# Attention: the maxima of a strip's four parts are brought together by a mask and one constant product

## The chip, the cores and the metric

One core of a Trainium2 chip runs the kernel. The time is device microseconds of one execution; the numbers of before are the median of three runs. All tiles are fp32. TensorE multiplies, VectorE reduces and transposes 32x32 blocks, ScalarE does the exponentials, SyncE (SP) issues the DMAs.

## The reference

Two layers of an encoder over 512 prompt tokens and 2048 sample tokens. Each layer projects the input, runs three head groups (a recurrence, attention, a gated mixer), and projects back. The change is in the attention, six heads, each with 96 features in queries and keys and 64 in values:

```python
s = jnp.einsum('bqhd,bkhd->bhqk', q_blk, kf) * scale     # scale = 96 ** -0.5
p = jax.nn.softmax(s, axis=-1)
return jnp.einsum('bhqk,bkhd->bqhd', p, v)
```

For every query the softmax needs one number to subtract from its scores, the same for all keys.

## The kernel before

`mla_attention` (line 1803) is one stage per layer. A tile of scores has its 128 partitions in four parts of 32. All four parts hold the same 32 queries, and each part another quarter of the keys: the scores' products write 32 partitions each. So one query's maximum is spread over four partitions, p, p+32, p+64 and p+96.

The work runs in steps m, 204 a layer: a head has 17 slots (one for the prompt, 16 tiles of 128 sample queries), two column tiles a slot. A column tile is two PSUM banks, 1024 columns. In a sample step it holds 2 strips of 32 queries with 512 keys a part; in the head's two prompt steps it holds 8 strips with 128 keys a part. `units_of(m)` is that 2 or 8. Three pairs of banks take turns; bank 6 collects the outputs, bank 7 (`BANK_F`) the small products. Four sample tiles (8 steps) or the prompt (2 steps) are a group, with its own sums and output.

Each engine runs its own list over m, and semaphores join them:

- TensorE (lines 1959 to 2045), step m: `scores(m)` (line 1979), the wait for the bias of m-2, `fold_sums` for a finished group (line 1993), `turn_max(m-1)` (line 2000), `weigh` (line 2027, two blocks of keys times probabilities, of a group finished at least three steps ago), `spread_max(m-1)` (line 2010). An fp32 product is two passes, so it shows as two weight loads and two matmuls.
- VectorE (2076 to 2133), step m: `cross_maxima(m-1)` (line 2091), `invert_sums` (2097), `maxima(m)` (2086), `flip(m-2)`, the 32x32 transpose of the probabilities (2108), `normalise` of a group (2115 and 2120).
- ScalarE (2048 to 2073): the copy of a finished group's output (2071), then for m-2 the copy of the bias from PSUM with the factor -SCALE (2054) and the exponentials with their sums (2061), one a strip.
- SP (1890 to 1956) loads queries, keys, values and the constants `fold` (line 1922).

How a strip's maxima come together: `maxima` gives each partition its own maximum in `mx`. `turn_max` multiplies with slices of the identity, which puts the four parts of `mx` side by side on partitions 0 to 31. `cross_maxima` takes the maximum of the four into `mr`. `spread_max` copies it back onto all four parts by four products, and ScalarE negates and scales it into `nb`, the bias of the exponentials. `fold` is a 128x32 matrix that has a one where the partition's number modulo 32 is the column: with it as weights, a product adds the four parts.

Of the kernel before, what the change touches and what calls it, by code (L numbers as in the profile page):

```python
# [27 lines left out]
P = 128  # L28
# [26 lines left out]

R_ADAB, R_QKW, R_LNW, R_LNB, R_ALL = np.cumsum([0, 3 * D, 2 * DQK, CW, CW]).tolist()

K_ID, K_BD, K_MA, K_KX, K_BX, K_RST, K_HS, K_HT, K_Q, K_ALL = np.cumsum(
    [0, 128, 128, 512, 4 * CH, SUB, 512, BA * (32 * (BA - 1) + HA), P, SUB]).tolist()


def slot_of(kind, parity):
# [33 lines left out]
@contextmanager  # L96
def stage(nc, names):

    with ExitStack() as ctx:
        sems = [ctx.enter_context(nc.semaphore(f"{n}_{next(STAGES)}")) for n in names.split()]  # L100
        with nc.Block() as block:
            yield (block, *sems)
        for s in sems:
            nc.sync.sem_clear(s)
        nc.all_engine_barrier()
# [1697 lines left out]
def mla_attention(l, late, late_in, qk, odd_out, tile0, tile0_in, last_head_sent, nc, d, ps, kc, col, amod, eps, ident):  # L1803
# [10 lines left out]
    NCH = 2 * NS  # L1814
    BANK_O, BANK_F = 6, 7
    QH, QB = G // 2, G // 2 // SUB
    F_SUM, F_TURN, F_SPREAD = 0, QB, QB + 8 * NPART
    LAST_IN_WO = HB - 2 + HB % 2
    QUAD, STORES = 2 * SUB, 4 * GROUPS

# [4 lines left out]
    def units_of(m):  # L1825

        return 2 * TPG if slots[m // 2][1] == 0 else 2
# [15 lines left out]
    def summed_in(m):  # L1843
        return [g for g, i in due[m] if final_pair((g, i))] if 0 <= m < len(due) else []
# [14 lines left out]
    with ExitStack() as ctx:  # L1859
        def sb(name, shape):  # L1860
            return ctx.enter_context(nc.sbuf_tensor(f"att{l}_" + name, shape, F32))
# [8 lines left out]
        oT = sb("oT", [P, 2, QH])  # L1870
        tT = sb("tT", [P, QH])
        mx = sb("mx", [P, 2, 2 * TPG])
        mr = sb("mr", [P, 2, 2 * TPG])
        nb = sb("nb", [P, 2, 2 * TPG])
        sums = sb("sums", [P, 2, GROUPS, TPG, NPART])
        rec = sb("rec", [P, 2, QB])
# [6 lines left out]
        def banks_of(m):  # L1883
            return 2 * (m % 3)

        with stage(nc, "in0 in1 first_in second_in v_in0 v_in1 scored maxed max_turned crossed spread negated exps flipped summed o_out folded inverted normed sent0 sent1 zeroed fold_in chain") as (
                block, in0, in1, first_in, second_in, v_in0, v_in1, scored, maxed, max_turned, crossed, spread, negated, exps, flipped, summed, o_out, folded, inverted, normed, sent0, sent1, zeroed, fold_in, chain):
            arrived, v_in, sent = (in0, in1), (v_in0, v_in1), (sent0, sent1)

            @block.sync  # L1890
            def _(sp):
# [3 lines left out]
                def load_keys(h, c0, c1, sem):  # L1895
                    sp.dma_start(heads_in[h % 2][0:DQK, K0 + c0:K0 + c1], d["qkt"][(HB + h) * DQK:(HB + h + 1) * DQK, c0:c1]).then_inc(sem, 16)
# [19 lines left out]

                load_queries(0, 0, T0, first_in)
                load_keys(0, 0, T0, first_in)
                load_keys(0, T0, T, second_in)
                load_queries(0, T0, T0 + G, second_in)  # L1920
                load_queries(0, T0 + G, T, arrived[0])
                sp.dma_start(fold[:, :], d["consts"][:, K_Q:K_ALL]).then_inc(fold_in, 16)
                load_v(0)
                load_queries(1, 0, T, arrived[1])
                load_keys(1, 0, T, arrived[1])
# [33 lines left out]
            def _(pe):  # L1959
# [22 lines left out]
                def fold_sums(g):  # L1982

                    h, k = divmod(g, GROUPS)
                    if g == 0:
                        pe.wait_ge(fold_in, 16)
                    pe.wait_ge(exps, last_chunk[g] + 1)
                    if g:
                        pe.wait_ge(inverted, g)
                    for e in range(2):  # L1990
                        for x in range(2):
                            r = QUAD * e + SUB * x
                            last = pe.matmul(ps[r:r + SUB, BANK_F, F_SUM:F_SUM + QB], fold[:, 0:SUB], sums[:, h % 2, k, 2 * e:2 * e + 2, :].rearrange("p j u -> p (j u)"), start=True, stop=True)
                    last.then_inc(folded, 1)

                def turn_max(m):
                    pe.wait_ge(maxed, m + 1)
                    n = units_of(m)
                    for c in range(NPART):
                        last = pe.matmul(ps[0:SUB, BANK_F, F_TURN + n * c:F_TURN + n * (c + 1)], ident[:, SUB * c:SUB * (c + 1)], mx[:, m % 2, 0:n], start=True, stop=True)  # L2000
                    last.then_inc(max_turned, 1)

                def spread_max(m, inverted_by_now):

                    pe.wait_ge(crossed, m + 1)
                    if inverted_by_now:
                        pe.wait_ge(inverted, inverted_by_now)
                    n, at_ = units_of(m), F_SPREAD + 8 * (m % 2)
                    for c in range(NPART):
                        last = pe.matmul(ps[SUB * c:SUB * (c + 1), BANK_F, at_:at_ + n], ident[:, 0:SUB], mr[:, m % 2, 0:n], start=True, stop=True)  # L2010
                    last.then_inc(spread, 1)

                def weigh(g, i):
                    h, k = divmod(g, GROUPS)
# [14 lines left out]
                    if final_pair((g, i)):  # L2029
                        last.then_inc(summed, 1)  # L2030

                pe.wait_ge(zeroed, 4)
                for m in range(len(due) + 2):
                    if m < NCH:
                        scores(m)
                    if 2 <= m <= NCH + 1:
                        pe.wait_ge(negated, m - 1)
                    for g in folds[m]:
                        fold_sums(g)
                    if 1 <= m <= NCH:  # L2040
                        turn_max(m - 1)
                    for u in due[m] if m < len(due) else []:
                        weigh(*u)
                    if 1 <= m <= NCH:
                        spread_max(m - 1, folded_by[m])

            @block.scalar
            def _(a):
                def exponentials(m):
                    h, s = slots[m // 2]  # L2050
                    k, n, b0 = group_of(m) % GROUPS, units_of(m), banks_of(m)
                    at_ = F_SPREAD + 8 * (m % 2)
                    a.wait_ge(spread, m + 1)
                    a.activation(nb[:, m % 2, 0:n], ps[:, BANK_F, at_:at_ + n], ACT.Copy, scale=-SCALE).then_inc(negated, 1)  # L2054
                    if m >= 4:
                        a.wait_ge(flipped, m - 3)
                    a.wait_ge(negated, m + 1)
                    w = 2 * G // n
                    for i in range(n):
                        j, u = (2 * (m % 2) + i // NPART, i % NPART) if s == 0 else ((s - 1) % TPG, 2 * (m % 2) + i)  # L2060
                        last = a.activation(pr[:, m % 4, w * i:w * (i + 1)], ps[:, b0 + w * i // G, w * i % G:w * i % G + w], ACT.Exp,  # L2061
                                            bias=nb[:, m % 2, i:i + 1], scale=SCALE, accum_out=sums[:, h % 2, k, j, u:u + 1])
                    last.then_inc(exps, 1)

                a.wait_ge(zeroed, 4)
                for m in range(2, len(due) + 2):
                    for g in summed_in(m - 1):
                        a.wait_ge(summed, g + 1)
                        if g >= 2:
                            a.wait_ge(normed, g - 1)  # L2070
                        a.activation(oT[:, g % 2, :], ps[:, BANK_O, 0:QH], ACT.Copy).then_inc(o_out, 1)
                    if m - 2 < NCH:
                        exponentials(m - 2)

            @block.vector
            def _(v):
                ch = Chain(v, chain)
                for b in range(2):
                    v.memset(sums[:, b, :, :, :], 0.0).then_inc(zeroed, 1)
                v.memset(mr[:, :, :], 0.0).then_inc(zeroed, 1)  # L2080
                v.memset(mx[:, :, :], 0.0).then_inc(zeroed, 1)

                def maxima(m):
# [1 line left out]
                    v.wait_ge(scored, m + 1)  # L2085
                    v.tensor_reduce(mx[:, m % 2, 0:n], ps[:, b0:b0 + 2, :].rearrange("p b (u k) -> p (b u) k", u=n // 2), AX.X, ALU.max).then_inc(maxed, 1)  # L2086

                def cross_maxima(m):
                    n = units_of(m)
                    v.wait_ge(max_turned, m + 1)  # L2090
                    v.tensor_reduce(mr[0:SUB, m % 2, 0:n], ps[0:SUB, BANK_F, F_TURN:F_TURN + n * NPART].rearrange("p (c n) -> p n c", n=n), AX.X, ALU.max).then_inc(crossed, 1)  # L2091

                def invert_sums(g):
                    if g >= 2:
# [15 lines left out]
                def normalise(g):  # L2110
# [6 lines left out]
                    if h >= 2 and k == 0:  # L2117
# [2 lines left out]
                    v.tensor_tensor(outs[h % 2][:, TPG * k:TPG * (k + 1), :].rearrange("p n c -> p (n c)").rearrange("p (b c) -> p b c", c=SUB),  # L2120
                                    tT[:, :].rearrange("p (b c) -> p b c", c=SUB), rec[:, g % 2, :].unsqueeze(2).to_broadcast([P, QB, SUB]), ALU.mult).then_inc(normed, 1)

                for m in range(len(due) + 2):
                    if 1 <= m <= NCH:
                        cross_maxima(m - 1)
                    for g in folds[m]:
                        invert_sums(g)
                    if m < NCH:
                        maxima(m)
                    if 2 <= m < NCH + 2:  # L2130
                        flip(m - 2)
                    for g in summed_in(m - 2):
                        normalise(g)

# [289 lines left out]
def shape_constants():  # L2424
# [4 lines left out]
    k[:, K_ID:K_ID + P] = a == b  # L2429
    k[:, K_BD:K_BD + P] = chunk  # L2430
    k[:, K_Q:K_Q + SUB] = a % SUB == np.arange(SUB)[None, :]
    half, j, i = a // CH, a % CH, np.arange(CH)[None, :]
    same = j // SUB == i // SUB
    for s in range(2):
# [70 lines left out]
```

## Time and profile before

| | before |
|---|---|
| median of 3 runs | 4988.72 us (4988.69 to 5009.5) |
| the profiled execution | 4992.56 us |
| its span, first to last instruction | 4990.8 us |
| granted TensorE clock, mean of the span | 0.976 |
| TensorE matmuls, 54972 | 4711.4 us, 94% |
| VectorE, 4928 | 3235.3 us, 65% |
| ScalarE, 4646 | 2039.0 us, 41% |
| the two attention stages | from 1526 to 2163 us and from 4020 to 4655 us |

Busy times are of one execution, the profiled one; the time of that execution is the span and a little around it. A group of instructions in the profile has its line, its engine, what it writes and reads, its shapes, its count, the busy time and mean duration of one, and the idle time of the engine ahead of it with the instruction that ended it.

### The profile page before, as it was taken

How to read it: one execution, taken by the hardware profiler on the slowest of the kernel's cores; microseconds unless marked ns; L12 is line 12 of the kernel's file. 1: busy time of each engine (PE TensorE's matmuls, PEld its weight loads, DVE VectorE, ACT ScalarE, POOL GpSimd, SP SyncE). 2: the span in 40 equal slices, each digit the busy share in tenths (PEclk: the TensorE clock that was granted, in tenths of full speed). 3: DMA queues.
4: the chain of work that ended last, by engine and by line, in shares of the span. 5: the costliest groups of instructions: out<-in, count | busy, mean ns of one | idle time of the engine just before them, and what ended most of it. 6: DMA issues, size and time to landing. Idle time of an engine off the chain costs nothing. (4 is left out here: it accounts for less than half of the span.)

```text
span 4990.8 us, 129285 instructions
## 1 busy us (share of the span) xinstructions
PE 4711.4 (94%) x54972; PEld 2930.0 (59%) x54972; DVE 3235.3 (65%) x4928; ACT 2039.0 (41%) x4646; POOL 889.0 (18%) x1230
## 2 busy tenths in 40 slices
PE   8999999989997999989979999999899989999899
PEld 6788444467774544444468884444678745445454
DVE  4555488645666888856545554877466668888565
ACT  1121465445664555521111215554456545555211
POOL 3454000024330000011134440000233300000111
PEclk9999999999999999999999999999999989999999
DMA  5322566456652111155343225664565521111443
GB/s 224 116 100 96 199 209 213 159 159 166 165 143 63 45 30 38 41 173 211 111 156 120 96 98 197 213 217 153 162 173 162 137 61 45 31 37 41 152 169 115
DMA packets 578106, 648.17 MB, mean 130 GB/s; under 512 B 233968, under 2 KB 458736, under 8 KB 567936
## 3 DMA queue, kind: packets, MB, share of 16 engines
q1 hardware_dynamic: 576944, 638.80, 40.9%
q8 instruction: 440, 7.21, 0.6%
q14 instruction: 130, 1.06, 0.1%
q10 hardware_dynamic: 592, 1.10, 0.1%
HBM read 372.64 MB, written 267.13 MB: 128 GB/s over the span
## 5 line engine op out<-in xcount | busy, mean ns | idle before, releaser
L2061 ACT ACTIVATE att_pr<-ps,att_nb 128x512 f32<-128x512 f32 (+1 forms) x960 | 587.9, 621 | 38.2 <-ACT att_nb L2054 1.5
L2384 PE MATMUL ps<-w_out,fin_yT 128*128 128x512 f32 x1280 | 569.8, 599 | 1.3 <-ACT fin_yT L2246 1.3
L2086 DVE TENSOR_REDUCE att_mx<-ps 128x2 f32<-128x1024 f32 (+1 forms) x408 | 488.3, 1197 | 14.2 <-PE ps L1979 14.2
L2108 DVE STREAM_TRANSPOSE att_PT<-att_pr 128x1024 f32<-128x1024 f32 x384 | 469.8, 1223 | 1.9 <-ACT att_pr L2061 1.9
L1979 PE MATMUL ps<-w_out 96*32 96x512 f32 (+1 forms) x3840 | 408.5, 548 | 29.6 <-DMA w_out<-s_qkt 22.2
L2027 PE MATMUL ps<-att_PT,att_V 128*32 128x256 f32 x6144 | 426.4, 391 | 8.5 <-issue 5.7
L1979 PE MATMUL ps<-qk 96*32 96x512 f32 (+1 forms) x3840 | 397.3, 534 | 5.1 <-ACT att_pr L2061 2.7
L2384 PEld LDWEIGHTS ps<-w_out,fin_yT 128*128 128x128 f32 x1280 | 239.2, 192 | 274.2 <-issue 274.2
L598 PE MATMUL ps<-feat_Ts,feat_Ss 128*128 128x256 f32 x1680 | 374.5, 379 | 0.6 <-DVE feat_Ts L502 0.6
L996 PE MATMUL ps<-w_both,prep_hT 128*128 128x512 f32 (+1 forms) x832 | 354.1, 581 | 0.0
L598 PEld LDWEIGHTS ps<-feat_Ts,feat_Ss 128*128 128x128 f32 x1680 | 319.3, 190 | 44.8 <-issue 1.4
L2263 POOL TENSOR_SCALAR fin_rv<-fin_st 128x1 f32<-128x1 f32 x40 | 17.7, 442 | 1714.9 <-DVE fin_st L2281 1714.9
L2000 PEld LDWEIGHTS ps<-att_mx,kc 128*32 128x32 f32 x3264 | 165.4, 114 | 213.6 <-issue 212.3
L996 PEld LDWEIGHTS ps<-w_both,prep_hT 128*128 128x128 f32 x832 | 156.6, 190 | 190.2 <-issue 186.7
L1458 POOL TENSOR_SCALAR scan_ss<-scan_ss 128x2 f32<-128x2 f32 x40 | 8.9, 224 | 1416.1 <-ACT scan_csq L1500 1416.1
L2054 ACT ACTIVATE att_nb<-ps 128x2 f32<-128x2 f32 (+1 forms) x408 | 70.4, 172 | 453.8 <-PE ps L2010 453.5
L1638 DVE TENSOR_TENSOR scan_tok<-ps,scan_u 64x384 f32<-64x384 f32 x160 | 88.8, 555 | 243.1 <-PE ps L1763 240.8
L2027 PEld LDWEIGHTS ps<-att_PT,att_V 128*32 128x32 f32 x6144 | 183.7, 111 | 70.5 <-issue 12.8
L1979 PEld LDWEIGHTS ps<-w_out 96*32 96x32 f32 x3840 | 114.9, 114 | 146.3 <-issue 140.5
L2061 ACT ACTIVATION_READ_ACCUMULATOR att_pr<-ps,att_nb 128x1 f32 x960 | 191.9, 200 | 0.0
L2091 DVE TENSOR_REDUCE att_mr<-ps 32x2 f32<-32x8 f32 (+1 forms) x408 | 62.9, 154 | 197.3 <-PE ps L2000 196.7
L996 PE MATMUL ps<-w_both,hT 128*128 128x512 f32 (+1 forms) x448 | 189.4, 580 | 0.0
(299 smaller groups left out, 8961.0 us busy)
## 6 DMA issues: line engine op xcount, KB each, us to landing
s_sc<-prep_sc SPq DMA_DIRECT2D x20, 3072.0 KB, 9.0
scan_src<-s_sc SPq DMA_DIRECT2D x104, 384.0 KB, 4.9
s_qkt<-scan_qT SPq DMA_DIRECT2D x40, 576.0 KB
s_zf<-feat_co SPq DMA_DIRECT2D x88, 256.0 KB, 2.5
src<-s_sc SPq DMA_DIRECT2D x56, 384.0 KB, 5.0
s_ht<-feat_hT SPq DMA_DIRECT2D x10, 2048.0 KB, 16.9
s_zt<-st SPq DMA_DIRECT2D x80, 256.0 KB, 3.6
fin_z<-s_zt SPq DMA_DIRECT2D x30, 576.0 KB, 5.4
```

The lines of the kernel that those rows point to most:

```text
L598: last = pe.matmul(ps[:, bank_, 0:HN], weights[:, k, :], moving[:, k, :], start=start and k == 0, stop=stop and k == HK - 1, skip_group_ch ...
L996: last = pe.matmul(ps[:, tiles.bank(pieces[n]), 0:c1 - c0], hT[j % NH][:, k, :], w[:, k, :], start=(k == 0), stop=(k == KD - 1))
L1638: last = v.tensor_tensor(out_, ps[HALF[p], bank_of[u]:bank_of[u] + 2, c0:c0 + BA * CH].rearrange("p o (m i) -> p o m i", m=BA), u0[HALF[p] ...
L1979: last = pe.matmul(ps[SUB * c:SUB * (c + 1), bank_, into], w[0:DQK, q:q + SUB], w[0:DQK, k:k + keys], start=True, stop=True)
L2000: last = pe.matmul(ps[0:SUB, BANK_F, F_TURN + n * c:F_TURN + n * (c + 1)], ident[:, SUB * c:SUB * (c + 1)], mx[:, m % 2, 0:n], start=True, ...
L2027: last = pe.matmul(ps[r:r + SUB, BANK_O, 0:QH], V[:, KB0 + kb if k else kb, SUB * x:SUB * (x + 1)], PT[:, kb, QH * e:QH * (e + 1)], start= ...
L2054: a.activation(nb[:, m % 2, 0:n], ps[:, BANK_F, at_:at_ + n], ACT.Copy, scale=-SCALE).then_inc(negated, 1)
L2061: last = a.activation(pr[:, m % 4, w * i:w * (i + 1)], ps[:, b0 + w * i // G, w * i % G:w * i % G + w], ACT.Exp, bias=nb[:, m % 2, i:i + 1 ...
L2086: v.tensor_reduce(mx[:, m % 2, 0:n], ps[:, b0:b0 + 2, :].rearrange("p b (u k) -> p (b u) k", u=n // 2), AX.X, ALU.max).then_inc(maxed, 1)
L2091: v.tensor_reduce(mr[0:SUB, m % 2, 0:n], ps[0:SUB, BANK_F, F_TURN:F_TURN + n * NPART].rearrange("p (c n) -> p n c", n=n), AX.X, ALU.max).t ...
L2108: v.transpose(into, pr[:, m % 4, :].rearrange("p (u k q) -> p u k q", u=n, q=SUB)).then_inc(flipped, 1)
L2384: last = pe.matmul(b, yT[n % TPG][:, k, :], wo[:, k, G * c:G * (c + 1)], start=(k == 0), stop=(k == KD - 1))
```

## The change

A mask replaces the turn. VectorE multiplies `mx` with `fold[:, 32:36]`, a new constant of four columns: column c is -SCALE on the partitions of part c and zero elsewhere. The result `mm` has 4 x n columns, and each row is zero outside its own part's columns. One product with `fold[:, 0:32]` per part of the output then adds the four partitions of a query: since only one of them is not zero in each column, the sum is a copy, and every partition gets all four scaled and negated maxima. VectorE's minimum over the four is the bias, written to `nb`.

In the lists: TensorE loses `turn_max` and `spread_max` and has `fold_max(m-1)` in the turn's place. Its wait for the reciprocal moves to ahead of `fold_sums`. ScalarE loses the copy of the bias. VectorE's step begins with `negate_maxima(m-1)` and has `mask_maxima(m)` behind `flip(m-2)`, ahead of `normalise`. VectorE waits for `fold` before its first step, and SP issues that load third instead of sixth; it has 36 columns instead of 32.

```diff
-                def turn_max(m):
-                    pe.wait_ge(maxed, m + 1)
-                    n = units_of(m)
+                def fold_max(m):
+                    pe.wait_ge(masked, m + 1)
+                    n = NPART * units_of(m)
                     for c in range(NPART):
-                        last = pe.matmul(ps[0:SUB, BANK_F, F_TURN + n * c:F_TURN + n * (c + 1)], ident[:, SUB * c:SUB * (c + 1)], mx[:, m % 2, 0:n], start=True, stop=True)
-                    last.then_inc(max_turned, 1)
-                def spread_max(m, inverted_by_now):
-
-                    pe.wait_ge(crossed, m + 1)
-                    if inverted_by_now:
-                        pe.wait_ge(inverted, inverted_by_now)
-                    n, at_ = units_of(m), F_SPREAD + 8 * (m % 2)
-                    for c in range(NPART):
-                        last = pe.matmul(ps[SUB * c:SUB * (c + 1), BANK_F, at_:at_ + n], ident[:, 0:SUB], mr[:, m % 2, 0:n], start=True, stop=True)
-                    last.then_inc(spread, 1)
+                        last = pe.matmul(ps[SUB * c:SUB * (c + 1), BANK_F, F_MAX:F_MAX + n], fold[:, 0:SUB], mm[:, m % 2, 0:n], start=True, stop=True)
+                    last.then_inc(max_folded, 1)
...
                     if 2 <= m <= NCH + 1:
                         pe.wait_ge(negated, m - 1)
+                    if m and folded_by[m - 1]:
+                        pe.wait_ge(inverted, folded_by[m - 1])
                     for g in folds[m]:
                         fold_sums(g)
                     if 1 <= m <= NCH:
-                        turn_max(m - 1)
+                        fold_max(m - 1)
                     for u in due[m] if m < len(due) else []:
                         weigh(*u)
-                    if 1 <= m <= NCH:
-                        spread_max(m - 1, folded_by[m])
...
-                    a.wait_ge(spread, m + 1)
-                    a.activation(nb[:, m % 2, 0:n], ps[:, BANK_F, at_:at_ + n], ACT.Copy, scale=-SCALE).then_inc(negated, 1)
...
-                def cross_maxima(m):
+                def mask_maxima(m):
+
                     n = units_of(m)
-                    v.wait_ge(max_turned, m + 1)
-                    v.tensor_reduce(mr[0:SUB, m % 2, 0:n], ps[0:SUB, BANK_F, F_TURN:F_TURN + n * NPART].rearrange("p (c n) -> p n c", n=n), AX.X, ALU.max).then_inc(crossed, 1)
+                    v.wait_ge(maxed, m + 1)
+                    v.tensor_tensor(mm[:, m % 2, 0:NPART * n].rearrange("p (c n) -> p c n", n=n), mx[:, m % 2, 0:n].unsqueeze(1).to_broadcast([P, NPART, n]),
+                                    fold[:, SUB:SUB + NPART].unsqueeze(2).to_broadcast([P, NPART, n]), ALU.mult).then_inc(masked, 1)
+
+                def negate_maxima(m):
+                    n = units_of(m)
+                    v.wait_ge(max_folded, m + 1)
+                    v.tensor_reduce(nb[:, m % 2, 0:n], ps[:, BANK_F, F_MAX:F_MAX + n * NPART].rearrange("p (c n) -> p n c", n=n), AX.X, ALU.min).then_inc(negated, 1)
...
+                v.wait_ge(fold_in, 16)
                 for m in range(len(due) + 2):
                     if 1 <= m <= NCH:
-                        cross_maxima(m - 1)
+                        negate_maxima(m - 1)
...
                     if 2 <= m < NCH + 2:
                         flip(m - 2)
+                    if m < NCH:
+                        mask_maxima(m)
                     for g in summed_in(m - 2):
                         normalise(g)
```

## Rows read from the trace of the kernel before

**Rows 1.** The page, engines: busy us (share of the span) and instructions.

```profile
PE 4711.4 (94%) x54972; PEld 2930.0 (59%) x54972; DVE 3235.3 (65%) x4928; ACT 2039.0 (41%) x4646; POOL 889.0 (18%) x1230
```

**Rows 2.** Busy time by stretch, the two attention stages, with granted clock, DMA, GB/s.

```profile
1526.00:2163.00 637.00, 612.38 (x10608) 313.46 (x10608) 521.31 (x702) 356.88 (x1195) 0.00 (x0) 0.98 0.20 46
...
4020.00:4655.00 635.00, 612.38 (x10564) 311.63 (x10556) 521.31 (x702) 357.01 (x1195) 0.00 (x0) 0.97 0.19 45
```

**Rows 3.** Timeline, steps in mid-head: start us, us, engine, line, [idle before <-releaser].

```profile
1902.93 0.36 PE L2000 MATMUL ps<-att_mx,kc 128*32 128x2 f32 x7
...
1903.13 0.42 PE L2027 MATMUL ps<-att_PT,att_V 128*32 128x256 f32 x3
...
1903.36 0.15 DVE L2091 TENSOR_REDUCE att_mr<-ps 32x2 f32<-32x8 f32 x1 [0.37 <-PE ps L2000]
1903.45 1.20 DVE L2086 TENSOR_REDUCE att_mx<-ps 128x2 f32<-128x1024 f32 x1
...
1904.02 0.21 PE L2010 MATMUL ps<-att_mr,kc 128*32 128x2 f32 x7
...
1904.08 0.60 PE L1979 MATMUL ps<-qk 96*32 96x512 f32 x1
...
1904.58 1.22 DVE L2108 STREAM_TRANSPOSE att_PT<-att_pr 128x1024 f32<-128x1024 f32 x1
...
1905.73 0.39 DVE L2115 STREAM_TRANSPOSE att_tT<-att_oT 128x256 f32<-128x256 f32 x1
1905.83 0.36 PE L2000 MATMUL ps<-att_mx,kc 128*32 128x2 f32 x7
...
1906.50 0.15 DVE L2091 TENSOR_REDUCE att_mr<-ps 32x2 f32<-32x8 f32 x1
1906.58 1.20 DVE L2086 TENSOR_REDUCE att_mx<-ps 128x2 f32<-128x1024 f32 x1
...
1929.83 1.20 DVE L2086 TENSOR_REDUCE att_mx<-ps 128x2 f32<-128x1024 f32 x1
```

**Rows 4.** Timeline, an early step in which no values were weighted yet.

```profile
1551.60 0.39 PE L2000 MATMUL ps<-att_mx,kc 128*32 128x2 f32 x8
...
1552.03 0.15 DVE L2091 TENSOR_REDUCE att_mr<-ps 32x2 f32<-32x8 f32 x1
...
1552.24 0.24 PE L2010 MATMUL ps<-att_mr,kc 128*32 128x2 f32 x8 [0.25 <-DVE att_mr L2091]
```

**Rows 5.** Timeline, a step that folds a group's sums and inverts them.

```profile
1899.94 0.24 PE L1993 MATMUL ps<-att_sums,att_fold 128*32 128x8 f32 x8
...
1900.46 0.15 DVE L2091 TENSOR_REDUCE att_mr<-ps 32x2 f32<-32x8 f32 x1 [0.53 <-PE ps L2000]
...
1900.67 1.17 DVE L2086 TENSOR_REDUCE att_mx<-ps 128x2 f32<-128x1024 f32 x1
```

**Rows 6.** Small VectorE operations: by group (busy us, mean ns), last one min/median/max ns.

```profile
L208 DVE TENSOR_TENSOR amod<-ps,col 128x16 f32<-128x16 f32 x2 | 0.3, 170 | 0.8 <-PE ps L199 0.8
L2097 DVE RECIPROCAL att_rec<-ps 128x8 f32<-128x8 f32 x60 | 11.9, 199 | 0.0
L2091 DVE TENSOR_REDUCE att_mr<-ps x408: 115/154/180, 1532.1 to 4640.0; 32x2 f32<-32x8 f32 x128, 32x8 f32<-32x32 f32 x8
```

**Rows 7.** Timeline, VectorE, two maxima in a stretch at half clock.

```profile
1740.14 1.16 DVE L2086 TENSOR_REDUCE att_mx<-ps 128x2 f32<-128x1024 f32 x1
...
1745.65 1.20 DVE L2086 TENSOR_REDUCE att_mx<-ps 128x2 f32<-128x1024 f32 x1
```

**Rows 8.** Timeline, ScalarE between the two prompt steps of a head.

```profile
2055.66 0.21 ACT L2054 ACTIVATE att_nb<-ps 128x8 f32<-128x8 f32 x1
...
2055.97 0.37 ACT L2061 ACTIVATE att_pr<-ps,att_nb 128x128 f32<-128x128 f32 x1
```

**Rows 9.** Timeline, start of the first attention: SP's issue of the constants, first maxima.

```profile
1525.02 0.43 SPq L1922 DMA_DIRECT2D att_fold<-in_consts  x1
...
1529.74 1.22 DVE L2086 TENSOR_REDUCE att_mx<-ps 128x8 f32<-128x1024 f32 x1 [6.61 <-PE ps L1979]
```

More of the change, by code:

```diff
@@ L56 @@
 R_ADAB, R_QKW, R_LNW, R_LNB, R_ALL = np.cumsum([0, 3 * D, 2 * DQK, CW, CW]).tolist()
-K_ID, K_BD, K_MA, K_KX, K_BX, K_RST, K_HS, K_HT, K_Q, K_ALL = np.cumsum(
-    [0, 128, 128, 512, 4 * CH, SUB, 512, BA * (32 * (BA - 1) + HA), P, SUB]).tolist()
+K_ID, K_BD, K_MA, K_KX, K_BX, K_RST, K_HS, K_HT, K_Q, K_NS, K_ALL = np.cumsum(
+    [0, 128, 128, 512, 4 * CH, SUB, 512, BA * (32 * (BA - 1) + HA), P, SUB, P // SUB]).tolist()
 def slot_of(kind, parity):
@@ L1816, in mla_attention @@
     QH, QB = G // 2, G // 2 // SUB
-    F_SUM, F_TURN, F_SPREAD = 0, QB, QB + 8 * NPART
+    F_SUM, F_MAX = 0, QB
     LAST_IN_WO = HB - 2 + HB % 2
@@ L1872, in mla_attention @@
         mx = sb("mx", [P, 2, 2 * TPG])
-        mr = sb("mr", [P, 2, 2 * TPG])
+        mm = sb("mm", [P, 2, NPART * 2 * TPG])
         nb = sb("nb", [P, 2, 2 * TPG])
@@ L1884, in banks_of @@
             return 2 * (m % 3)
-        with stage(nc, "in0 in1 first_in second_in v_in0 v_in1 scored maxed max_turned crossed spread negated exps flipped summed o_out folded inverted normed sent0 sent1 zeroed fold_in chain") as (
-                block, in0, in1, first_in, second_in, v_in0, v_in1, scored, maxed, max_turned, crossed, spread, negated, exps, flipped, summed, o_out, folded, inverted, normed, sent0, sent1, zeroed, fold_in, chain):
+        with stage(nc, "in0 in1 first_in second_in v_in0 v_in1 scored maxed masked max_folded negated exps flipped summed o_out folded inverted normed sent0 sent1 zeroed fold_in chain") as (
+                block, in0, in1, first_in, second_in, v_in0, v_in1, scored, maxed, masked, max_folded, negated, exps, flipped, summed, o_out, folded, inverted, normed, sent0, sent1, zeroed, fold_in, chain):
             arrived, v_in, sent = (in0, in1), (v_in0, v_in1), (sent0, sent1)
@@ L1918, in _ @@
                 load_keys(0, 0, T0, first_in)
+                sp.dma_start(fold[:, :], d["consts"][:, K_Q:K_ALL]).then_inc(fold_in, 16)
                 load_keys(0, T0, T, second_in)
@@ L1921, in _ @@
                 load_queries(0, T0 + G, T, arrived[0])
-                sp.dma_start(fold[:, :], d["consts"][:, K_Q:K_ALL]).then_inc(fold_in, 16)
                 load_v(0)
@@ L1984, in fold_sums @@
                     h, k = divmod(g, GROUPS)
-                    if g == 0:
-                        pe.wait_ge(fold_in, 16)
                     pe.wait_ge(exps, last_chunk[g] + 1)
-                    if g:
-                        pe.wait_ge(inverted, g)
                     for e in range(2):
@@ L2030, in weigh @@
                         last.then_inc(summed, 1)
-                pe.wait_ge(zeroed, 4)
+                pe.wait_ge(zeroed, 3)
                 for m in range(len(due) + 2):
@@ L2051, in exponentials @@
                     k, n, b0 = group_of(m) % GROUPS, units_of(m), banks_of(m)
-                    at_ = F_SPREAD + 8 * (m % 2)
-                    a.wait_ge(spread, m + 1)
-                    a.activation(nb[:, m % 2, 0:n], ps[:, BANK_F, at_:at_ + n], ACT.Copy, scale=-SCALE).then_inc(negated, 1)
                     if m >= 4:
@@ L2063, in exponentials @@
                     last.then_inc(exps, 1)
-                a.wait_ge(zeroed, 4)
+                a.wait_ge(zeroed, 3)
                 for m in range(2, len(due) + 2):
@@ L2079, in _ @@
                     v.memset(sums[:, b, :, :, :], 0.0).then_inc(zeroed, 1)
-                v.memset(mr[:, :, :], 0.0).then_inc(zeroed, 1)
                 v.memset(mx[:, :, :], 0.0).then_inc(zeroed, 1)
@@ L2431, in shape_constants @@
     k[:, K_Q:K_Q + SUB] = a % SUB == np.arange(SUB)[None, :]
+    k[:, K_NS:K_ALL] = np.where(a // SUB == np.arange(P // SUB)[None, :], -DQK ** -0.5, 0.0)
     half, j, i = a // CH, a % CH, np.arange(CH)[None, :]
```

## The prediction, on record before the changed kernel ran

> **What bounds the kernel now.** The page comes first: TensorE is busy for 94% of the span and VectorE for 65% [rows 1]. That is an average over stages, and the change touches only the attention. The table by stage gives the two attention stages: 637 and 635 us, with VectorE busy 521.3 us in each (82%) and ScalarE 357 us [rows 2]. So two engines are near their limit there, and the shares don't say which one is the last.
>
> The timeline of one column-tile step does. TensorE's starts follow each other without a hole: the turn of the maxima at 1902.93, the weighted values at 1903.13, the spread at 1904.02, the next scores at 1904.08, the next turn at 1905.83 [rows 3]. These are 0.20, 0.89, 0.06 and 1.75 us, in all 2.90 us, and this is the step. VectorE, in the same step, waits 0.37 us for the turn [rows 3]. In the middle of a head it is so throughout: maxima of step 124 start at 1906.58 and those of step 132 at 1929.83, so 8 steps, one query group, take 23.25 us or 2.91 us each [rows 3]. TensorE paces the stage, and VectorE has only some 0.4 us of air in 2.90.
>
> **What the change takes from TensorE.** In a step it had 8 turn instructions (four fp32 products, two passes each) and 8 spread instructions; 8 fold instructions replace both. The turn costs 0.20 us because all eight write the same 32 partitions, one after the other; the spread costs 0.06 because its products go to four groups of partitions side by side [rows 3]. The new fold has the form of the fold of the sums (128x32 weights, 8 columns, four groups of partitions), which takes 0.24 us for eight instructions [rows 5], the same as the spread's eight [rows 4]. In the issue it should cost 0.06. TensorE alone would then need 0.06 + 0.89 + 1.75 = 2.70 us a step: 0.20 less. Were it still the pace, this would be 336 to 400 steps times 0.2, some 70 to 80 us.
>
> **What it adds to VectorE, and the loop it closes.** Today the maxima are ready a whole transpose before the turn wants them. In the new order VectorE goes: minimum of step m-1, maxima of m, transpose of m-2, mask of m; TensorE's fold of m can't start before that mask is done, and VectorE's next instruction is the minimum of m, which waits for that fold. Each step therefore holds one full trip from VectorE to TensorE and back, in which VectorE stands idle (behind the waiting minimum are queued the reciprocal, the maxima and the transpose). Around the loop:
> - minimum to maxima 0.08, as the cross reduce to maxima (1906.50 to 1906.58) [rows 3]. The minimum reads 128 partitions where that read 32, with as many columns;
> - maxima to transpose 1.13 (1903.45 to 1904.58), transpose to the instruction behind it 1.15 (1904.58 to 1905.73) [rows 3];
> - the mask itself. No row of before has it: it writes 8 columns from two SBUF inputs. Nearest is the VectorE product of 16 columns, 170 ns; the reciprocal of 8 columns takes 199, the shortest reduce 115 [rows 6]. I take 0.17 (same kind of operation), and keep 0.12 and 0.20;
> - mask's end to the fold 0.06 (cross reduce ends at 1552.18, spread starts at 1552.24), the fold 0.24, fold's end to the minimum 0.04 (turn ends at 1551.99, reduce starts at 1552.03) [rows 4].
>
> Sum: 0.08 + 1.13 + 1.15 + 0.17 + 0.06 + 0.24 + 0.04 = **2.87 us**. It is above TensorE's 2.70, so VectorE's loop becomes the pace and TensorE waits 0.17 us a step at the fold.
>
> One step of a group normalises, and this work fills the trip: 0.08 + 1.13 + 1.15, then 0.10 for the mask's place in the pipe (between the 0.08 behind the reduce and 0.13 for a reciprocal), and 0.77 from the output's transpose to the next reduce (1905.73 to 1906.50) [rows 3] make 3.23. One step has the reciprocal between reduce and maxima: 1900.46 to 1900.67 is 0.21 in place of 0.08, so 0.13 more [rows 5]. Eight steps: 7 x 2.87 + 3.23 + 0.13 = 23.45 against 23.25. With 4 groups a head, 6 heads and 2 layers there are 48 such groups: **+10 us**. The 0.2 us that leave TensorE are eaten by the mask and its trip.
>
> The transpose's row speaks here against a longer loop: it lasts 1.22, and the next instruction starts at 1.15, 0.07 before its end [rows 3]. The Trainium skill, VectorE: DVE Perf Modes, section "The DRAIN you can't avoid", has the next operation start only when the pipe is empty; by that rule alone the mask would come 0.07 us later, and the sum would be 24 us higher. By that rule the trace disagrees: 1.15 against 1.22.
>
> **What is left.**
> - ScalarE loses the copy of the bias (now VectorE's minimum writes it). Mostly this gives nothing, since ScalarE is busy 357 of 637 us [rows 2]. At the start of each head, in the two prompt steps with 8 exponentials each, ScalarE is the pace, and there the copy and what is around it take 0.31 us (2055.66 to 2055.97) [rows 8]. 24 such steps give at most 7 us; I take **-4**, since in one of the two ScalarE first waits to copy an output.
> - At half clock TensorE stays the pace: maxima start 5.51 us apart there (1740.14 to 1745.65) in place of 2.90 [rows 7, 3]. The granted clock of 0.98 and 0.97 is 25 + 38 = 63 us at 1.2 GHz in the two stages [rows 2], some 11 steps of 5.5 us. Each saves between the 0.20 of full clock and twice that; 0.3: **-3**.
> - The small load of the fold constants is issued before two larger loads and takes 0.43 us of SP's queue [rows 9]. The loads behind it slip by 0.43; they are wanted by the third step, and even the first maxima start only at 1529.74. VectorE now waits for it before those first maxima, 4.7 us after the load's issue even in the old place [rows 9]. Cost 0; if the cover were gone, a microsecond or two a layer. One memset less, and TensorE's wait for the reciprocal moved ahead of the fold: in order one step after it is made, so 0.
>
> Sum: +10 - 4 - 3 = **+3 us**. The profiled execution took 4992.6 us, 3.9 above the median of 4988.7 of the runs shown; its own forecast is 4995.6, and on the median's level **4992 us**.
>
> **The rivals.** A measurement of this kernel can tell about 0.5%, 25 us, from no change. 336 of the steps follow the loop, so 0.01 us in it is 3.4 us: slower by 25 begins at a loop of 2.94 us, faster by 25 at 2.79.
> - *The round trip is longer (slower).* The place is VectorE's minimum, waiting for the fold. Without the overlap behind the transpose (1.22 in place of 1.15) the loop is 2.94 and the time 5016; and with the reciprocal's 0.20 for the mask as well, 2.97 and 4992 + 34 = 5026; did the fold's products also run one after the other as the turn's (0.39 for eight [rows 4]), 3.12 and 5076. For it: the mask is an instruction that no row shows. Against it: the overlap and the side-by-side products are in the rows. From 2.94 on it decides.
> - *TensorE stays the pace (faster).* If the mask ends as soon as the shortest reduce (0.12), the loop is 2.82 and the time 4975. If it is hidden altogether, the floor is TensorE's 2.70: 7 x 2.70 + 3.23 + 0.13 = 22.26 a group, 48 x 0.99 = 48 us less than before, with the other terms 4934. Against it: nothing stands behind the mask in VectorE's order that could cover the trip except in one step of eight.
> - *The clock.* TensorE now waits a little in every step, where it had not. If the granted clock fell for longer, a step at half clock takes 5.5 in place of 2.87 us; to cost 25 us it would have to stay there for some 50 us more. Against: the waits are 0.17 us each, and 0.17 in 2.87 leaves TensorE busy for 94% of the step, its share of the whole span today [rows 1].
>
> **How the numbers follow.** Forecast 0.68, all of it within 0.5%. Longer trip 0.16, slower. TensorE stays the pace 0.11, faster. Clock 0.05, of which 0.02 slower and 0.03 within. So faster 0.11, same 0.71, slower 0.18. The range takes the loop from 2.80 to 2.94, 24 us to either side: 4968 to 5016; the outer cases lie beyond.
>
> **What would show it.** Right: maxima of neighbouring steps 2.87 apart and 23.4 for eight; VectorE's minimum waits some 0.34 us for the fold in seven steps of eight; TensorE waits for the mask in nearly every step; steps with a normalise 3.2. The mask's row near 170 ns, starting 0.07 before the transpose's end. Wrong: steps at 2.90 or 2.70 with no wait of TensorE for the mask; a fold of 0.4 us; a mask above 0.2; ScalarE waiting for the bias so long that the transpose waits for the exponentials.

## The result, and the profile after

| | before | after |
|---|---|---|
| median | 4994.6 us (18 runs) | 5014.7 us (18 runs) |
| ratio to before | 1 | 1.0038, 95% interval 1.0028 to 1.0048 |
| span of the profiled execution | 4990.8 us | 5016.7 us |
| 8 steps in mid-head | 23.25 us | 23.87 us |

The changed kernel takes 19 us more (14 to 24 by the interval), where 3 us more was forecast. It is inside the range and within the 0.5% that was called no change, but on its edge. The 18 runs of before lie 6 us above the three that the forecast used, so the ratio says more than the medians.

The engines' line of the page of the changed kernel answers to [rows 1]:

```profile
PE 4675.0 (93%) x51708; PEld 2852.9 (57%) x51708; DVE 3262.2 (65%) x5334; ACT 1969.9 (39%) x4238; POOL 889.7 (18%) x1230
```

TensorE has 3264 products less and VectorE 406 instructions more (408 masks, two memsets less); ScalarE has lost its 408 copies. By these totals TensorE is 36 us better off and VectorE, at 65% of the span, 27 us worse. The timeline of a step tells the rest. These are two steps in mid-head (start us, us, engine, line), to be read beside [rows 3]. DVE is VectorE, ACT ScalarE, PE TensorE, and PEld TensorE's weight loads:

```profile
1902.27 0.17 DVE L2080 TENSOR_REDUCE att_nb<-ps 128x2 f32<-128x8 f32 x1 [0.45 <-PE ps L1996]
1902.35 1.22 DVE L2068 TENSOR_REDUCE att_mx<-ps 128x2 f32<-128x1024 f32 x1
...
1902.89 1.93 PE L1979 MATMUL ps<-qk 96*32 96x512 f32 x16
...
1903.48 1.24 DVE L2097 STREAM_TRANSPOSE att_PT<-att_pr 128x1024 f32<-128x1024 f32 x1
...
1904.64 0.12 DVE L2074 TENSOR_TENSOR att_mm<-att_mx,att_fold 128x8 f32<-128x8 f32 x1
1904.88 0.16 PEld L1996 LDWEIGHTS ps<-att_mm,att_fold 128*32 128x32 f32 x5 [0.98 <-issue]
1904.91 0.22 PE L1996 MATMUL ps<-att_mm,att_fold 128*32 128x8 f32 x5
...
1904.97 0.19 PE L1996 MATMUL ps<-att_mm,att_fold 128*32 128x8 f32 x3
...
1905.22 0.17 DVE L2080 TENSOR_REDUCE att_nb<-ps 128x2 f32<-128x8 f32 x1 [0.45 <-PE ps L1996]
1905.30 1.22 DVE L2068 TENSOR_REDUCE att_mx<-ps 128x2 f32<-128x1024 f32 x1
...
1907.56 0.25 PE L1989 MATMUL ps<-att_sums,att_fold 128*32 128x8 f32 x8
...
1907.59 0.12 DVE L2074 TENSOR_TENSOR att_mm<-att_mx,att_fold 128x8 f32<-128x8 f32 x1
...
1907.77 0.16 PEld L1996 LDWEIGHTS ps<-att_mm,att_fold 128*32 128x32 f32 x8
...
1926.22 1.22 DVE L2068 TENSOR_REDUCE att_mx<-ps 128x2 f32<-128x1024 f32 x1
```

Read it around the loop that the prediction named. Minimum to maxima 0.08, maxima to transpose 1.13 (1902.35 to 1903.48), transpose to mask 1.16, the mask 0.12, and then 0.15 from the mask's end (1904.76) to the first product of the fold (1904.91), 0.25 for the fold and 0.06 to the minimum: 2.95 us. VectorE stands 0.45 us idle in front of both minima. The maxima of 1902.35 and 1926.22 are 8 steps apart: 23.87 us. TensorE now stands too: from its scores (1902.89) to the fold it takes 2.02 us, where the scores took 1.75 us to the turn before [rows 3].

One part does not fit the forecast. From the mask's start to the fold's first product there are 0.27 us (1904.64 to 1904.91). In the next step, where TensorE has just folded the sums of a group, it is 0.18 us (1907.59 to 1907.77). A query of the fold's wait gives what stands between. It is the line `pe.wait_ge(masked, m + 1)` of the changed kernel, on TensorE's queue (PEldq); the columns are count, ns minimum/median/maximum, first and last start:

```profile
L1993 PEldq EVENT_SEMAPHORE  x348: 51/51/51, 1535.4 to 4666.8; - x174
```

The first product of the fold has three waits: the bias of two steps ago, the reciprocal, and the mask. In 348 of the 408 steps, not in those that fold a group's sums, the wait for the mask goes out in a separate instruction ahead of the weight load. That instruction also holds the wait for the reciprocal, and the wait for the bias sits on the load. These other two are settled: what they wait for was done some 2 us before the mask.

### The profile page after: what moved, and what is told of

Same layout as the page of the kernel before. It is cut to its first block and busy times, and to the rows that moved or that the text cites. A ratio compares the mean times of both kernels' runs of the same rounds, so it can differ in the third digit from the quotient of the medians.

```text
span 5016.7 us, 122359 instructions
## 1 busy us (share of the span) xinstructions
PE 4675.0 (93%) x51708; PEld 2852.9 (57%) x51708; DVE 3262.2 (65%) x5334; ACT 1969.9 (39%) x4238; POOL 889.7 (18%) x1230
## 5 line engine op out<-in xcount | busy, mean ns | idle before, releaser
L1996 PEld LDWEIGHTS ps<-att_mm,att_fold 128*32 128x32 f32 x3264 | 79.9, 108 | 360.7 <-issue 355.0
L1979 PEld LDWEIGHTS ps<-w_out 96*32 96x32 f32 x3840 | 145.8, 113 | 168.7 <-issue 142.0
L2013 PEld LDWEIGHTS ps<-att_PT,att_V 128*32 128x32 f32 x6144 | 197.9, 111 | 56.6 <-issue 6.6
L1979 PEld LDWEIGHTS ps<-qk 96*32 96x32 f32 x3840 | 148.1, 111 | 136.6 <-issue 108.2
L2080 DVE TENSOR_REDUCE att_nb<-ps 128x2 f32<-128x8 f32 (+1 forms) x408 | 68.3, 167 | 195.7 <-PE ps L1996 195.7
```

The source lines that it names most:

```text
L1979: last = pe.matmul(ps[SUB * c:SUB * (c + 1), bank_, into], w[0:DQK, q:q + SUB], w[0:DQK, k:k + keys], start=True, stop=True)
L1996: last = pe.matmul(ps[SUB * c:SUB * (c + 1), BANK_F, F_MAX:F_MAX + n], fold[:, 0:SUB], mm[:, m % 2, 0:n], start=True, stop=True)
L2013: last = pe.matmul(ps[r:r + SUB, BANK_O, 0:QH], V[:, KB0 + kb if k else kb, SUB * x:SUB * (x + 1)], PT[:, kb, QH * e:QH * (e + 1)], start= ...
L2080: v.tensor_reduce(nb[:, m % 2, 0:n], ps[:, BANK_F, F_MAX:F_MAX + n * NPART].rearrange("p (c n) -> p n c", n=n), AX.X, ALU.min).then_inc(ne ...
```

## The experiments

All ratios are to the kernel before, of five rounds on the same chip.

**The place of the wait.** The three waits are called in another order:

```diff
+                    mask_first = 1 <= m <= NCH and not folds[m]
+                    if mask_first:
+                        pe.wait_ge(masked, m)
                     if 2 <= m <= NCH + 1:
                         pe.wait_ge(negated, m - 1)
                     if m and folded_by[m - 1]:
                         pe.wait_ge(inverted, folded_by[m - 1])
```

(and `fold_max` leaves its own wait out in those steps).

> The change with one thing moved: in every step without a fold of sums, TensorE's wait for the mask is written ahead of its wait for the bias of two steps ago, so that the wait for the mask sits on the fold's own weight load and the settled one becomes the separate wait instruction (in the changed kernel it is the other way round, 348 separate waits of 51 ns for the mask). Theory A (the separate wait lies on the trip from the mask to the fold): steps 2.89 instead of 2.95 us, mask's start to the minimum's start 0.52 instead of 0.58, 348 x 0.05 = 17 us less than the change, ratio to the kernel before about 1.000. Theory B (the extra 0.06 to 0.09 us is TensorE starting again after standing idle, whatever the waits): steps stay at 2.95, ratio 1.004.

Measured: 4983.3 us, ratio 0.9976 (0.9963 to 0.9988). The same stretch of its timeline:

```profile
1903.04 0.17 DVE L2084 TENSOR_REDUCE att_nb<-ps 128x2 f32<-128x8 f32 x1 [0.37 <-PE ps L1997]
1903.12 1.21 DVE L2072 TENSOR_REDUCE att_mx<-ps 128x2 f32<-128x1024 f32 x1
...
1904.25 1.23 DVE L2101 STREAM_TRANSPOSE att_PT<-att_pr 128x1024 f32<-128x1024 f32 x1
...
1905.41 0.12 DVE L2078 TENSOR_TENSOR att_mm<-att_mx,att_fold 128x8 f32<-128x8 f32 x1
1905.59 0.16 PEld L1997 LDWEIGHTS ps<-att_mm,att_fold 128*32 128x32 f32 x8 [0.92 <-DVE att_mm L2078]
1905.59 0.25 PE L1997 MATMUL ps<-att_mm,att_fold 128*32 128x8 f32 x8
...
1905.91 0.17 DVE L2084 TENSOR_REDUCE att_nb<-ps 128x2 f32<-128x8 f32 x1 [0.37 <-PE ps L1997]
1905.99 1.21 DVE L2072 TENSOR_REDUCE att_mx<-ps 128x2 f32<-128x1024 f32 x1
```

From the mask's start to the product there are 0.18 us (1905.41 to 1905.59) and the step is 2.87 us (1903.12 to 1905.99). Theory A holds in direction and place, theory B falls. The size was under-expected: the order was to give back 0.06 us a step (2.95 to 2.89) and gave 0.08 (0.09 on the trip, from 0.27 to 0.18), and against the change the run gains 31 us in the ratios (1.0038 to 0.9976), 348 x 0.08 = 28 of them by the steps.

**One more wait behind the mask's.**

```diff
                 def fold_max(m):
                     pe.wait_ge(masked, m + 1)
+                    if m and units_of(m) == 2 and units_of(m - 1) == 2:
+                        pe.wait_ge(exps, m)
```

> The change with one more wait behind the mask's in every sample step, for exponentials that have long been done. Theory A (each separate wait behind the mask costs its 51 ns on the trip): steps 3.00 instead of 2.95 us, some 330 x 0.05 = 17 us more than the change, ratio to the kernel before about 1.0075. Theory B (idle array, not waits): 2.95, ratio 1.004.

Measured: 5067.0 us, ratio 1.0142 (1.0121 to 1.0162). The trip again:

```profile
1904.69 0.12 DVE L2076 TENSOR_TENSOR att_mm<-att_mx,att_fold 128x8 f32<-128x8 f32 x1
1905.04 0.27 PEld L1998 LDWEIGHTS ps<-att_mm,att_fold 128*32 128x32 f32 x8 [1.25 <-issue]
1905.07 0.30 PE L1998 MATMUL ps<-att_mm,att_fold 128*32 128x8 f32 x7 [0.37 <-DVE att_mm L2076]
```

From the mask to the product 0.38 us instead of 0.27; most steps came out at 3.06 us. The direction is theory A's, and again the size was under-expected: 52 us more than the change instead of 17. 330 x 0.11 is 36 us. Part of the rest lies in single steps of 3.1 to 3.3 us, which this kernel has more of than any other. In 24 of them, two in each head, TensorE folds a group's sums, and the added wait is not settled as was expected: ScalarE copies a group's output first, and its exponentials end 0.11 us after the mask. These steps took 3.18 to 3.25 us, in the changed kernel 2.99. What the others wait for its trace doesn't show.

**The mask's wait alone.** Waits of the bias and of the reciprocal are left only in the steps that fold sums.

```diff
-                    if 2 <= m <= NCH + 1:
+                    if 2 <= m <= NCH + 1 and (folds[m] or m > NCH):
                         pe.wait_ge(negated, m - 1)
-                    if m and folded_by[m - 1]:
+                    if m and folded_by[m - 1] and folds[m]:
                         pe.wait_ge(inverted, folded_by[m - 1])
```

> The change with TensorE's two settled waits (bias of two steps ago, reciprocal) taken out of the steps that fold no sums: the mask's wait is the only one left and sits on the fold's weight load. Theory A (what costs is that the mask's wait is in an instruction of its own): the same as the run that reordered the waits, steps 2.87, ratio 0.997 to 0.998. Theory B (the gain there came from some other effect of the reordering): steps stay at 2.95, ratio 1.004.

Measured: 4991.1 us, ratio 0.9982 (0.9971 to 0.9994), steps of 2.87 us. It agrees with the reordered run within the intervals, by another edit; theory B of this expectation falls.

**One of the two settled waits out** (the first of these two edits alone).

> The change with only one of the two settled waits (the bias of two steps ago) taken out of the steps that fold no sums; the wait for the mask still goes out in an instruction of its own, and the reciprocal's wait sits on the weight load behind it. If what costs is the place of the mask's wait: as the change, steps 2.95 us, ratio 1.004. If it is the number of waits ahead of the fold: half or more of the gain, steps 2.87 to 2.91 us, ratio 0.998 to 1.001.

Measured: 5017.5 us, ratio 1.0036 (1.0024 to 1.0047), steps of 2.95 us. The wait is still in its own instruction:

```profile
L1993 PEldq EVENT_SEMAPHORE  x344: 51/51/51, 1547.9 to 4669.3; - x172
```

Here the separate instruction holds the mask's wait alone, and costs the same. So one wait fewer does nothing as long as the one that comes last stands in the separate instruction.

**The mask's work without its trip.** The kernel before, with an idle mask behind its transpose:

```diff
                     if 2 <= m < NCH + 2:
                         flip(m - 2)
+                    if m < NCH:
+                        n = units_of(m)
+                        v.wait_ge(maxed, m + 1)
+                        v.tensor_tensor(mm[...], mx[...], kc[:, 0:NPART]..., ALU.mult)
```

> The kernel before with the mask's VectorE instruction added behind the transpose (same shapes, another constant), its result read by nobody. Theory A (the mask's busy time is nothing, only the trip it opens costs): VectorE's wait for the turn falls from 0.4 to 0.3 us in the steps, which stay at 2.90 us; ratio 1.000, at most 1.001. Theory C (VectorE is full): each of the 408 masks costs its 0.09 to 0.17 us, 35 to 70 us, ratio 1.007 to 1.014.

Measured: 4996.0 us, ratio 1.0001 (0.9989 to 1.0014). Its timeline around the idle mask:

```profile
1907.02 1.22 DVE L2109 STREAM_TRANSPOSE att_PT<-att_pr 128x1024 f32<-128x1024 f32 x1
1908.17 0.11 DVE L2136 TENSOR_TENSOR att_mm<-att_mx,kc 128x8 f32<-128x8 f32 x1
1908.70 0.15 DVE L2092 TENSOR_REDUCE att_mr<-ps 32x2 f32<-32x8 f32 x1 [0.42 <-PE ps L2001]
1908.78 1.20 DVE L2087 TENSOR_REDUCE att_mx<-ps 128x2 f32<-128x1024 f32 x1
```

The mask runs 1.15 us behind the transpose's start and VectorE still waits 0.42 us for the turn in this step. Over all steps its waits for the turn fell from 196.7 us (344 times) to 167.9 us (292 times), and the step most often met stays at 2.90 us. 408 masks cost nothing measurable where nobody waits for them: what the change pays for is the trip.

**The trip covered.** The kernel of the first experiment, with the mask ahead of the transpose:

```diff
                     if m < NCH:
                         maxima(m)
+                        mask_maxima(m)
                     if 2 <= m < NCH + 2:
                         flip(m - 2)
-                    if m < NCH:
-                        mask_maxima(m)
```

> The first run's kernel with VectorE's mask between its maxima and the transpose, so that the trip to TensorE runs beside the transpose. Theory A (the change is slow only because the trip is exposed): TensorE's 2.70 us becomes the pace except in the steps with a normalise, where VectorE has some 3.3; eight steps about 22.2 us against 23.25 before, 50 us less, ratio about 0.990. Theory C (VectorE is full, since the mask waits for its own engine's maxima to be written: 0.07 + 0.06 + 0.12 us more): steps 2.8 to 2.85, ratio 0.995 to 1.0.

Measured: 4893.7 us, ratio 0.9793 (0.9773 to 0.9814), 2% faster than before and twice the expected gain. VectorE's timeline, a step behind one that normalises:

```profile
1903.42 0.16 DVE L2084 TENSOR_REDUCE att_nb<-ps 128x2 f32<-128x8 f32 x1
1903.50 1.21 DVE L2072 TENSOR_REDUCE att_mx<-ps 128x2 f32<-128x1024 f32 x1
1904.74 0.17 DVE L2078 TENSOR_TENSOR att_mm<-att_mx,att_fold 128x8 f32<-128x8 f32 x1
1904.83 1.24 DVE L2101 STREAM_TRANSPOSE att_PT<-att_pr 128x1024 f32<-128x1024 f32 x1
1905.99 0.13 DVE L2084 TENSOR_REDUCE att_nb<-ps 128x2 f32<-128x8 f32 x1
1906.04 1.21 DVE L2072 TENSOR_REDUCE att_mx<-ps 128x2 f32<-128x1024 f32 x1
```

No wait is left on VectorE here, and its step is 2.54 us: 0.05 + 1.24 + 0.09 + 1.16. The mask's wait for its own engine's maxima costs 0.11 us (1.24 where the transpose followed at 1.13), and its own place only 0.09. Theory C, a VectorE that is full at 2.8 us, falls. How the two engines share the pace is seen in a whole group of the same kernel, in another place of a head:

```profile
1860.05 1.21 DVE L2072 TENSOR_REDUCE att_mx<-ps 128x2 f32<-128x1024 f32 x1
...
1862.47 1.90 PE L1979 MATMUL ps<-qk 96*32 96x512 f32 x16
...
1864.19 0.23 PE L1997 MATMUL ps<-att_mm,att_fold 128*32 128x8 f32 x8
1864.25 1.05 PE L2014 MATMUL ps<-att_PT,att_V 128*32 128x256 f32 x16
...
1865.12 1.90 PE L1979 MATMUL ps<-qk 96*32 96x512 f32 x16
...
1878.34 0.17 DVE L2084 TENSOR_REDUCE att_nb<-ps 128x2 f32<-128x8 f32 x1 [0.39 <-PE ps L1997]
1878.42 1.21 DVE L2072 TENSOR_REDUCE att_mx<-ps 128x2 f32<-128x1024 f32 x1
...
1881.77 1.21 DVE L2072 TENSOR_REDUCE att_mx<-ps 128x2 f32<-128x1024 f32 x1
```

TensorE's own step is 1.72 + 0.06 + 0.87 = 2.65 us (1862.47 to 1865.12), without a hole: scores, fold, weighted values. VectorE's last step is the one that normalises (3.35), and the steps of 2.54 behind such a step make it up again, until VectorE stands in front of the minimum once more (0.39 at 1878.34). The 8 steps take 21.72 us (1860.05 to 1881.77), 2.72 each, nearly TensorE's own pace. Theory A is right about the trip; its group was too long, since it added the normalise step to seven steps at TensorE's pace, and VectorE takes it back in steps shorter than TensorE's. Mid-head is about half of the gain. In the profiled executions (from maxima to maxima) the last 24 steps of all heads together take 781.5 us in place of 830.1 before, and the heads' starts (two prompt steps and the first eight sample steps) 348 in place of 402. TensorE is at the half clock for some 19 us of those starts in place of 53.

**The same with the waits left as the change has them** (only the diff above).

> The change with the mask ahead of the transpose and nothing else; the mask's wait on TensorE stays in its separate instruction. Theory A (a separate wait costs only where TensorE stands waiting for it): in most steps TensorE arrives after the mask, so steps are 2.55 to 2.65 us as in the run that moved both, ratio 0.980 to 0.984. Theory B (the separate wait costs its place in every step): 0.05 to 0.09 us more a step than that run, ratio 0.985 or above.

Measured: 4896.8 us, ratio 0.9799 (0.9781 to 0.9817). The two agree. With the trip covered, where the wait for the mask stands no longer matters: theory A holds, B falls.

**Both, with the mask's wait alone** (this diff and that of the third experiment).

> The mask ahead of the transpose and the mask's wait alone on the fold, to see how far the change can be carried. If both gains add where each binds: as the run with the mask before the transpose or a little less, 4885 to 4900 us, ratio 0.977 to 0.980; if TensorE's separate waits cost in its own pace too, 0.05 us in each of 348 steps less, ratio 0.975.

Measured: 4902.8 us, ratio 0.9813 (0.9793 to 0.9833), no gain over the two above; the first expectation's ratio was 0.977 to 0.980, so it is a little missed, and the second falls. Of a cost of the separate waits in TensorE's own pace nothing is seen.

**Another cover.** The first experiment's kernel again, with VectorE's step in the order maxima of m, minimum of m-1, mask of m, transpose of m-2:

```diff
+                    if m < NCH:
+                        maxima(m)
                     if 1 <= m <= NCH:
                         negate_maxima(m - 1)
                     for g in folds[m]:
                         invert_sums(g)
-                    if m < NCH:
-                        maxima(m)
+                    if m < NCH:
+                        mask_maxima(m)
                     if 2 <= m < NCH + 2:
                         flip(m - 2)
-                    if m < NCH:
-                        mask_maxima(m)
```

> The first run's kernel with VectorE's step in the order maxima of m, minimum of m-1, mask of m, transpose of m-2: the trip for m-1 runs beside the maxima of m, and the minimum fills the wait of the mask for the maxima. Theory A: no trip is exposed, VectorE needs 1.13 + 0.08 + 0.12 + 1.16 = 2.5 us, TensorE's 2.70 us is the pace; eight steps about 21.8 us with the normalise, 70 us less than before, ratio about 0.986. Theory C (ScalarE or the scores' banks bind next, since the bias comes 1.1 us later in the step): steps 2.8 us or more, ratio 0.992 or above.

Measured: 4912.6 us, ratio 0.9831 (0.9808 to 0.9853). The maxima in mid-head:

```profile
1878.32 1.22 DVE L2072 TENSOR_REDUCE att_mx<-ps 128x2 f32<-128x1024 f32 x1
...
1889.75 1.22 DVE L2072 TENSOR_REDUCE att_mx<-ps 128x2 f32<-128x1024 f32 x1
...
1892.25 1.19 DVE L2072 TENSOR_REDUCE att_mx<-ps 128x2 f32<-128x1024 f32 x1
...
1899.92 1.23 DVE L2072 TENSOR_REDUCE att_mx<-ps 128x2 f32<-128x1024 f32 x1
1902.57 1.23 DVE L2072 TENSOR_REDUCE att_mx<-ps 128x2 f32<-128x1024 f32 x1
```

The steps lie between 2.50 us, VectorE catching up (1889.75 to 1892.25), and TensorE's 2.65 (1899.92 to 1902.57). 8 steps take 21.60 us (1878.32 to 1899.92), near theory A's 21.8, and theory C falls. Yet the kernel is 0.4% slower than the one with the mask moved (the two intervals overlap slightly), whose 8 steps take 21.72 us. In the profiled executions the difference lies at the heads' starts: they take 377 us here and 348 there, with some 35 and 19 us of them at the half clock, while the last 24 steps of the heads take 774.8 us here and 781.5 there. At a head's start there is this:

```profile
1634.19 0.96 PE L1979 MATMUL ps<-qk 96*32 96x128 f32 x26 [3.28 <-issue]
...
1636.12 3.48 PE L1979 MATMUL ps<-qk 96*32 96x512 f32 x16
```

TensorE stands 3.28 us in the middle of a prompt step's scores, where the profile shows nothing that it waits for, and the 16 score instructions behind it take 3.48 us in place of 1.9: the lower clock (granted 0.50 from 1635.60 to 1638.80, which is 1.2 GHz). Such stalls come in every kernel here, at one head's start or another. What they wait for, the loading of instructions for one, no run tests, and why they fall differently is open.

## Why the prediction was right, and by how much it was off

- *TensorE is the pace, VectorE has 0.4 us of air*: right. An idle mask in that air changed nothing (1.0001).
- *A loop through the mask and the fold takes the pace*: right. VectorE's own waits don't show it: 196 us in 352 of 408 steps in front of the minimum, and as much in front of the cross reduce before (both views below). TensorE's do: it reaches the fold 0.27 us later than its scores took to the turn before. And the run that moves the mask alone, and so covers the trip, is 2.0% faster than before, where the change is 0.4% slower.
- *The loop is 2.87 us*: the mechanism was right and the size off. With the wait on the load the loop measured 2.87, but with four terms off by a little and in both directions (the mask 0.12 for 0.17, the fold's end to the minimum 0.06 to 0.07 for 0.04, the fold 0.25 for 0.24, transpose to mask 1.16 for 1.15); that they cancel is luck. The term that was mis-sized in the changed kernel is "mask's end to the fold 0.06": it measured 0.15, because it was read from a product whose last wait sat on its own load [rows 4], while the new product's last wait stands in a separate instruction. Eight steps came to 23.87 in place of 23.45, 0.42 x 48 = 20 us. The reordered run had the 0.06 and came to 0.9976.
- *The overlap behind the transpose (1.15)*: 1.16. The prediction sets this row against the Trainium skill, VectorE: DVE Perf Modes, section "The DRAIN you can't avoid"; the same paragraph adds that an operation that is not held starts earlier, so the row does not contradict the section as a whole.
- *One normalise in eight steps, 48 in all*: too few. A head has five groups with the prompt's, so 60 normalise. In ten heads the second eight sample steps hold two, one of them 3.39 us long: they take 24.27 us, before 23.25. That is 4 us that the forecast did not count.
- *The normalise step 3.23*: 3.22. *The minimum waits some 0.34 us*: 0.45, and 0.37 with the wait on the load.
- *ScalarE's copy -4 and the half clock -3*: not shown, and the second went another way than forecast. In the profiled executions the last 24 steps of all heads together took 859.2 us in place of 830.1, 29 more, and the heads' starts 394 in place of 402, 8 less. Within those starts TensorE was at the half clock for some 24 us in place of 53. The forecast counted what a step at the half clock would save, not that there would be fewer of them. 29 us less at the half clock are worth up to 14 us (an estimate: half of them, where TensorE is the pace), so they cover the 8 by themselves, and a saving by the copy is not seen.
- *The load of the constants costs nothing*: the first maxima follow TensorE's scores as before, with 6.65 us of idle time in front of them that ends with the scores, not with the load.
- *TensorE alone would need 2.70*: it was 2.65. The floor of the faster rival, 4934 us, was too high as well: the covered trip gives 0.9793, which is 4885 on the level of the forecast's median. A group there takes 21.72 us in place of 22.26, 0.54 x 48 = 26 of these 49 us; the other 23 were not followed up; the heads' starts, which took 54 us less than before with less of the half clock, are the place to look. The fold's 0.06 in TensorE's sequence was right (1864.19 to 1864.25).
- *The longer trip (slower)*: its mechanism was the nearest to what happened, by another cause than the two it named: neither the overlap behind the transpose nor the mask's duration, but a wait.
- *The clock*: the granted clock did not fall, it rose. Its mean is 0.980 over the 18 runs of the change and 0.977 over 17 runs of the kernel before. What the forecast said against this rival held: the short waits at the fold cost no clock. But part of what the groups lost came back by the clock, which nothing in the forecast foresaw, and so it is partly luck that the time stayed within the range.

```profile
L2080 DVE TENSOR_REDUCE att_nb<-ps x408: 157/167/194, 1533.8 to 4667.2; 128x2 f32<-128x8 f32 x128, 128x8 f32<-128x32 f32 x8
...
  PE ps L1996: 195.7, 352
```

These are the minimum's line and its releaser (us in total, times), from which the 352 steps are read. For the cross reduce of the kernel before the same view has:

```profile
  PE ps L2000: 196.7, 344
```

## What to carry to other kernels

When a change closes a loop between two engines, count the loop and not the engines' work: 0.2 us a step saved on the pacing engine were worth nothing while the other stood idle for 0.45 us of the loop behind a small instruction, and moving that instruction ahead of a long one turned +0.4% into -2.0%. Put the wait that is settled last on the instruction itself (in these kernels the wait called first sat on the weight load, and the others went out separately), and look in the trace whether it did.

## What the runs showed of the hardware

- A TensorE wait in its own instruction shows as 51 ns. On a trip where TensorE already stands waiting it costs more: 0.09 us from the mask to the first product (0.27 against 0.18), and a second one behind it 0.11 us (0.38). Where TensorE comes later than the event it costs nothing that can be measured (0.9793 against 0.9799).
- A VectorE instruction of 8 columns costs 0.09 us of VectorE's time between two long ones, though it lasts 0.17, and 0.11 more if it waits for the reduce just ahead of it.
